# A weight-streaming decoder step: quarter units at the end, their low parts, and the final root

## The chip, the cores and the metric

The kernel runs on 8 cores of one Trainium2 chip. All cores run the same program, each on its own share of the tokens. The time is the device time of one execution, from start to end on the slowest core, in microseconds.

## The reference

One layer of a hybrid decoder is computed for 16 meta tokens and 512 prompt tokens, and for 8 sample tokens with caches of 128 keys:

```python
hn = rms_norm(h, norm1_g);  b, c, xc, q, k, v = split(hn @ w_in)
yc = rms_norm(b * conv3(c * xc), conv_norm_g)
ya = rms_norm(sliding_window_attention(rope(q), rope(k), v, sinks), attn_norm_g)
h  = h + concat(yc, ya) @ w_out
h  = h + (silu(hn2 @ w_gate) * (hn2 @ w_up)) @ w_down      # hn2 = rms_norm(h, norm2_g)
y  = h * rsqrt(mean(h * h) + 1e-6) * final_norm_g
```

All of it is fp32: `D_MODEL` 2048, `D_FF` 5632. The new keys, values and convolution rows are outputs too. A core owns 64 prompt tokens and one sample token. With the two tokens ahead of them it carries 67 rows, of which the last 65 are its output `y`.

## The kernel before

Each core reads every weight once, 184 units of 1 MB. A unit holds four 128x512 tiles, so that an SBUF partition has 2048 numbers of it. Units 0 to 35 are `w_in`, 36 to 51 `w_out`, 52 to 139 `w_gate` and `w_up`, and 140 to 183 `w_down`: 11 units for each of the four 512-column parts of the output. SP issues the transfers into a ring of ten landing buffers `raw`. It issues unit n once TensorE is done with unit n - 10 (`unit_done`).

A product in fp32 precision is made of three fp32r products. ScalarE rounds a unit (`hi`: `w_hi`, line 637, or lines 633 for a quarter). The rest, `raw - w_hi`, is the low part `w_lo`: VectorE makes 1664 of the 2048 columns (line 854), GpSimd the last 384 (line 1128). TensorE then runs three matmuls per tile, lines 418 to 420: high by high, high by low, low by high. TensorE waits for VectorE ahead of a unit's first tile and for GpSimd ahead of its fourth.

The units in `FINE` go in quarters: unit 0 and units 175 to 183 (`LAST - 8` on). There each tile is a transfer of its own with its own semaphore, ScalarE rounds it by itself (line 633), VectorE makes the low parts of tiles 0, 2 and 3 (line 849), and GpSimd that of tile 1 (`POOL_TILE`). The functions `hi_parts` and `lo_parts` count how far the semaphores `hi_made` and `lo_made` have come at a tile.

The order of each engine's program is written out by hand in loops over the units. Work between them hangs on unit numbers. For each 512-column part c of the output, VectorE adds the down projection to `h1` (line 1027, `residual2`) and multiplies by the final gain into `x_blk` (line 1030), and ScalarE squares it and sums the squares into column 8 + c of `ss` (line 656, `square_h2`). After the last part VectorE adds the four sums (line 1033), ScalarE takes the root (line 646), VectorE the reciprocal (line 1106). VectorE then scales columns 0 to 1279 (line 1108) and SP stores them. ScalarE scales the other 768 (line 828) and stores them on its own queue. Each `store` is two transfers, of 64 rows and of 1 row (lines 363 and 364).

The automatic table loads of ScalarE stand where a function needs another table than the one that is loaded. Names of tiles stand in the rows without numbers at their end: `h` is `h1`, `f_hi` the high part of the hidden layer.

## Time and profile before

| | us |
|---|---|
| median of 3 runs | 627.64 |
| lowest and highest | 626.53, 629.22 |
| the profiled execution's own time | 627.16 |
| its span, slowest core (core 2) | 625.6 |
| spans of the eight cores | 618.2 to 625.6 |
| TensorE busy | 559.6 (89%) |
| VectorE, ScalarE, GpSimd busy | 454.4, 401.2, 476.4 |
| weights and other reads from HBM | 196.17 MB, 316 GB/s over the span |

The page comes from one execution and one core, the slowest. Engine names in rows are PE (TensorE), PEld (its weight loads), DVE (VectorE), ACT (ScalarE), POOL (GpSimd) and SP (the queue of SyncE). A line number names the line of the kernel that issued the instruction. Ends of matmuls are modelled, so two starts are a better measure than one duration. Starts are counted from the start of the span. The idle time in brackets is that of the engine before the instruction, with what ended it.

### The profile page before, as it was taken

What the parts mean: (1) busy time and instruction counts of PE and PEld (TensorE: products, weight loads), DVE (VectorE), ACT (ScalarE), POOL (GpSimd) and SP (SyncE); (2) the same over time, 40 slices, a digit from 0 to 9 for tenths busy, and PEclk for the clock granted to TensorE, in tenths of its full rate; (3) what the DMA queues carried; (4) which work ended last, traced back from release to release, by engine and by line L of the source; (5) the groups of instructions that cost most, each with busy time, mean ns of one, the idle gap of its engine ahead of it and who ended that gap; (6) DMA issues with size and microseconds to landing.
All of it is one profiled execution on the core that took longest, in us unless ns stands there. A gap on an engine that the chain in (4) does not pass through costs nothing.

```text
span 625.6 us, 7864 instructions; the slowest of 8 cores (618.2 to 625.6 us)
## 1 busy us (share of the span) xinstructions
PE 559.6 (89%) x2450; PEld 324.7 (52%) x2450; DVE 454.4 (73%) x361; ACT 401.2 (64%) x358; POOL 476.4 (76%) x219
## 2 busy tenths in 40 slices
PE   3897998899899999998999999899898998989693
PEld 2564565566456565654545555455454544545352
DVE  3999979979689998656666666656666665576961
ACT  4664668776588776666666666666666656667742
POOL 2762673977798399888888888988888887898750
PEclk9898999999899999999999999999999999999988
DMA  8999999999999999999999999999999999999921
GB/s 226 327 332 310 312 329 340 337 337 335 331 320 338 336 314 347 335 339 337 330 340 334 340 335 337 339 321 340 340 342 337 339 323 338 340 336 314 307 102 34
DMA packets 33042, 197.90 MB, mean 316 GB/s; under 512 B 4012, under 2 KB 4678, under 8 KB 10596
## 3 DMA queue, kind: packets, MB, share of 16 engines
q1 hardware_dynamic: 32408, 195.93, 94.2%
q0 software_dynamic: 368, 1.23, 0.6%
q8 instruction: 21, 0.34, 0.2%
q10 hardware_dynamic: 226, 0.24, 0.1%
q14 instruction: 19, 0.16, 0.1%
HBM read 196.17 MB, written 1.21 MB: 316 GB/s over the span
## 4 chain that ended last, share of the span: by engine, by line
PE 37%; DMA 36%; DVE 11%; ACT 6%; issue 6%; POOL 1%; SPq 0%; DVEq 0%; ACTq 0%; POOLq 0%
DMA raw<-w_ff_in 19%; DMA raw<-w_down_in 15%; PE bank L418 12%; PE bank L419 12%; PE bank L420 12%; DVE w_lo L854 6%; ACT w_hi L637 4%; DMA raw<-w_in_in 2%; POOL w_lo L1128 1%; DVE mo_lo L872 1%; DVE w_lo L849 1%; DVE rot L883 1%; PE bank L426 1%; DVE h L1027 0%; ACT mo_hi L652 0%
## 5 line engine op out<-in xcount | busy, mean ns | idle before, releaser
L1128 POOL TENSOR_TENSOR w_lo<-raw,w_hi 128x384 fp32r<-128x384 f32 (+1 forms) x184 | 445.5, 2431 | 126.9 <-ACT w_hi L637 108.6
L854 DVE TENSOR_TENSOR w_lo<-raw,w_hi 128x1664 fp32r<-128x1664 f32 x174 | 353.2, 2043 | 136.4 <-ACT w_hi L637 135.4
L637 ACT ACTIVATE w_hi<-raw 128x2048 fp32r<-128x2048 f32 x174 | 332.4, 1916 | 154.6 <-DMA raw<-w_ff_in 81.2
L418 PE MATMUL bank<-w_hi,hn_hi 128*67 128x512 f32 x352 | 139.3, 396 | 6.4 <-DVE w_lo L854 5.8
L419 PE MATMUL bank<-w_lo,hn_hi 128*67 128x512 f32 x352 | 138.5, 394 | 0.0
L420 PE MATMUL bank<-w_hi,hn_lo 128*67 128x512 f32 x352 | 138.3, 393 | 0.0
L418 PE MATMUL bank<-w_hi,x_hi 128*67 128x512 f32 (+1 forms) x160 | 66.3, 414 | 22.3 <-DVE w_lo L854 12.1
L418 PE MATMUL bank<-w_hi,f_hi 128*67 128x512 f32 x176 | 71.1, 404 | 14.3 <-DVE w_lo L854 8.3
L418 PEld LDWEIGHTS bank<-w_hi,hn_hi 128*67 128x67 f32 x352 | 48.3, 137 | 48.9 <-issue 19.4
L419 PE MATMUL bank<-w_lo,f_hi 128*67 128x512 f32 x176 | 70.2, 399 | 0.0
L420 PE MATMUL bank<-w_hi,f_lo 128*67 128x512 f32 x176 | 70.1, 398 | 0.0
L420 PEld LDWEIGHTS bank<-w_hi,hn_lo 128*67 128x67 f32 x352 | 48.3, 137 | 32.9
L419 PE MATMUL bank<-w_lo,x_hi 128*67 128x512 f32 (+1 forms) x160 | 65.2, 407 | 0.0
L420 PE MATMUL bank<-w_hi,x_lo 128*67 128x512 f32 (+1 forms) x160 | 65.1, 407 | 0.0
L419 PEld LDWEIGHTS bank<-w_lo,hn_hi 128*67 128x67 f32 x352 | 48.3, 137 | 28.7
L418 PEld LDWEIGHTS bank<-w_hi,f_hi 128*67 128x67 f32 x176 | 24.5, 139 | 40.5 <-issue 27.0
L418 PEld LDWEIGHTS bank<-w_hi,x_hi 128*67 128x67 f32 (+1 forms) x160 | 23.9, 149 | 38.4 <-issue 26.1
L420 PEld LDWEIGHTS bank<-w_hi,f_lo 128*67 128x67 f32 x176 | 24.6, 140 | 17.0 <-issue 1.0
L419 PEld LDWEIGHTS bank<-w_lo,f_hi 128*67 128x67 f32 x176 | 24.7, 140 | 13.9 <-issue 0.8
L420 PEld LDWEIGHTS bank<-w_hi,x_lo 128*67 128x67 f32 (+1 forms) x160 | 23.8, 149 | 15.2 <-issue 1.6
L419 PEld LDWEIGHTS bank<-w_lo,x_hi 128*67 128x67 f32 (+1 forms) x160 | 24.0, 150 | 13.6 <-issue 1.4
L849 DVE TENSOR_TENSOR w_lo<-raw,w_hi 128x512 fp32r<-128x512 f32 x30 | 25.7, 907 | 5.0 <-ACT w_hi L633 4.9
(147 smaller groups left out, 338.2 us busy)
## 6 DMA issues: line engine op xcount, KB each, us to landing
raw<-w_ff_in SPq DMA_DIRECT2D x88, 1024.0 KB, 23.5
raw<-w_in_in SPq DMA_DIRECT2D x35, 1024.0 KB, 20.9
raw<-w_down_in SPq DMA_DIRECT2D x35, 1024.0 KB, 24.4
raw<-w_out_in SPq DMA_DIRECT2D x16, 1024.0 KB, 13.8
raw<-w_down_in SPq DMA_DIRECT2D x36, 256.0 KB, 11.4
x_t<-x_t_in SPq DMA_DIRECT2D x4, 390.0 KB, 10.9
raw<-w_in_in SPq DMA_DIRECT2D x4, 256.0 KB, 7.9
g_fin<-g_fin_in POOLq DMA_DIRECT2D x1, 536.0 KB, 10.9
```

What stands on the lines that cost most here:

```text
L418: mm(out, hi, w[0], start=first and k == 0, stop=False)
L419: mm(out, hi, w[1], start=False, stop=False)
L420: done = mm(out, lo, w[0], start=False, stop=last and k == UK - 1)
L426: done = pe.transpose(o, src[0:rows, P * i:P * i + P], ident[0:rows, 0:rows])
L637: act.activation(w_hi[:, n % SPLIT, :], raw[:, n % RAW, :], ACT.Copy).then_inc(s.hi_made, 1)
L849: dve.tensor_tensor(w_lo[:, n % RAW, k_part(k)], raw[:, n % RAW, k_part(k)], w_hi[:, n % SPLIT, k_part(k)].bitcast(F32), ALU.subtract).the ...
L854: dve.tensor_tensor(w_lo[:, n % RAW, 0:N_DVE], raw[:, n % RAW, 0:N_DVE], w_hi[:, n % SPLIT, 0:N_DVE].bitcast(F32), ALU.subtract).then_inc( ...
L872: dve.scalar_tensor_tensor(out=out[:, i, :], in0=src[:, i, :], scalar=gain(at, i), in1=hi[:, i, :].bitcast(F32), op0=ALU.mult, op1=ALU.sub ...
L883: dve.scalar_tensor_tensor(out=rot[0:rows, i, 0:n, :], in0=x[a], scalar=rstd[0:rows, col:col + 1], in1=turn, op0=ALU.mult, op1=ALU.mult).t ...
L1128: pool.tensor_tensor(w_lo[:, n % RAW, cols], raw[:, n % RAW, cols], w_hi[:, n % SPLIT, cols].bitcast(F32), ALU.subtract).then_inc(s.lo_poo ...
```

## The change

- `FINE` shrinks to units 0, 182 and 183. Units 175 to 181 are whole again: one transfer, one rounding, 1664 columns on VectorE and 384 on GpSimd.
- In units 182 and 183 (`WHOLE`) VectorE makes all four low parts, and GpSimd has nothing to do. `lo_parts` and TensorE's waits follow.
- A root of a number that nobody uses stands in ScalarE's program at unit 150, so that the table for Sqrt is loaded there.
- The first three sums of squares are added on VectorE behind unit 179, divided by 2048 and given EPS. This `mean3` is the bias of the last root, whose input is the fourth sum alone. The sum of four in between goes.
- A `store` is one transfer of 65 rows.

```diff
--- before.py
+++ after.py
@@ -85,7 +85,8 @@
 U_END = U_DOWN + N_OUT * D_UNITS
 LAST = U_END - 1
 
-FINE = (0, *range(LAST - 8, U_END))
+WHOLE = (LAST - 1, LAST)
+FINE = (0, *WHOLE)
 POOL_TILE = 1
 X_ORDER = 12
 
@@ -125,7 +126,10 @@
 
 def lo_parts(n, k=UK - 1):
 
-    return n + (UK - 2) * fine_before(n) + ((1, 1, 2, 3)[k] if n in FINE else 1)
+    before = n + (UK - 2) * (n > 0) + (UK - 1) * sum(w < n for w in WHOLE)
+    if n in WHOLE:
+        return before + k + 1
+    return before + ((1, 1, 2, 3)[k] if n == 0 else 1)
 
 
 class Semaphores:
@@ -223,6 +227,7 @@
         self.rootf_made = sem("rootf_made")
         self.rstdf_made = sem("rstdf_made")
         self.yg_made = sem("yg_made")
+        self.sqrt_ready = sem("sqrt_ready")
         self.y_made = sem("y_made")
         self.y_made_act = sem("y_made_act")
 
@@ -249,6 +254,8 @@
         ident = sb("ident", [P, P])
         ones = sb("ones", [P, 1])
         eps = sb("eps", [P, 1])
+        unused = sb("unused", [P, 1])
+        mean3 = sb("mean3", [BLK, 1])
 
         rstd = sb("rstd", [P, 6])
         ss = sb("ss", [P, 12])
@@ -360,8 +367,7 @@
 
         def store(engine, cols):
 
-            engine.dma_start(t["y"][0:OWN, cols], y[O0:SMP, cols]).then_inc(s.y_stored, 16)
-            engine.dma_start(t["y"][OWN:OWN + 1, cols], y[SMP:BLK, cols]).then_inc(s.y_stored, 16)
+            engine.dma_start(t["y"][:, cols], y[O0:BLK, cols]).then_inc(s.y_stored, 16)
 
         def heads(a):
 
@@ -395,7 +401,7 @@
 
             sp.wait_ge(s.y_made, 1)
             store(sp, Y_DVE)
-            sp.wait_ge(s.y_stored, 4 * 16)
+            sp.wait_ge(s.y_stored, 2 * 16)
 
         @block.tensor
         def _(pe):
@@ -407,7 +413,10 @@
                     if ready:
                         pe.wait_ge(ready, k0 + k + 1)
                     if n in FINE:
-                        pe.wait_ge(*((s.lo_pool, n + 1) if k == POOL_TILE else (s.lo_made, lo_parts(n, k))))
+                        if n == 0 and k == POOL_TILE:
+                            pe.wait_ge(s.lo_pool, 1)
+                        else:
+                            pe.wait_ge(s.lo_made, lo_parts(n, k))
                     elif k == 0:
                         pe.wait_ge(s.lo_made, lo_parts(n))
                     elif k == N_DVE // CHUNK:
@@ -817,12 +826,16 @@
                         gate(r)
                     if n == ff_end(r, True) + 2 + AHEAD:
                         hidden_hi(r)
+                if n == U_DOWN + 10:
+                    act.activation(unused[:, :], eps[:, :], ACT.Sqrt).then_inc(s.sqrt_ready, 1)
                 for c in range(N_OUT - 1):
                     if n == U_DOWN + D_UNITS * (c + 1) + AHEAD:
                         square_h2(c)
             square_h2(N_OUT - 1)
             act.wait_ge(s.ssf_made, 1)
-            root(5, ss[0:BLK, 3:4], D_MODEL, s.rootf_made)
+            act.wait_ge(s.h2_squared, N_OUT)
+            act.activation(rstd[0:BLK, 5:6], ss[0:BLK, 11:12], ACT.Sqrt, bias=mean3[:, :], scale=1.0 / D_MODEL
+                           ).then_inc(s.rootf_made, 1)
 
             act.wait_ge(s.rstdf_made, 1)
             act.activation(y[:, Y_ACT], y[:, Y_ACT], ACT.Copy, scale=rstd[0:BLK, 5:6]).then_inc(s.y_made_act, 1)
@@ -843,7 +856,7 @@
                     for k in range(UK):
                         if n == 0:
                             x_low(k)
-                        if k == POOL_TILE:
+                        if n == 0 and k == POOL_TILE:
                             continue
                         dve.wait_ge(s.hi_made, hi_parts(n, k))
                         dve.tensor_tensor(w_lo[:, n % RAW, k_part(k)], raw[:, n % RAW, k_part(k)],
@@ -1097,10 +1110,14 @@
                 for c in range(N_OUT - 1):
                     if n == U_DOWN + D_UNITS * (c + 1) - 1 + AHEAD:
                         residual2(c)
+                if n == U_DOWN + D_UNITS * (N_OUT - 1) + 2 * AHEAD:
+                    dve.wait_ge(s.h2_squared, N_OUT - 1)
+                    dve.tensor_reduce(mean3[:, :], ss[0:BLK, 8:11], AX.X, ALU.add).then_inc(s.dve_step, step.up())
+                    settle()
+                    dve.tensor_scalar(mean3[:, :], mean3[:, :], 1.0 / D_MODEL, EPS, ALU.mult, ALU.add
+                                      ).then_inc(s.ssf_made, 1)
             residual2(N_OUT - 1)
 
-            dve.wait_ge(s.h2_squared, N_OUT)
-            total(3, 8, s.ssf_made)
             dve.wait_ge(s.rootf_made, 1)
             dve.wait_ge(s.yg_made, N_OUT)
             dve.reciprocal(rstd[0:BLK, 5:6], rstd[0:BLK, 5:6]).then_inc(s.rstdf_made, 1)
@@ -1154,7 +1171,8 @@
                                    ).then_inc(s.yc_squared, 1)
 
             for n in range(U_END):
-                lo(n)
+                if n not in WHOLE:
+                    lo(n)
                 if n < KT // UK:
 
                     four = x_t[:, UK * n:UK * n + UK, :]
```

VectorE's program from the middle of the last output part to the end, before the change. The 1664-column rows are whole units, the 512-column rows quarters, `h<-bank,h` is the residual of an output part:

```order
L854 TENSOR_TENSOR w_lo<-raw,w_hi 128x1664 x10
L849 TENSOR_TENSOR w_lo<-raw,w_hi 128x512 x3
L1027 TENSOR_TENSOR h<-bank,h 67x512
L1030 TENSOR_TENSOR x_blk<-h,g_fin 67x512
L849 TENSOR_TENSOR w_lo<-raw,w_hi 128x512 x24
L1027 TENSOR_TENSOR h<-bank,h 67x512
L1030 TENSOR_TENSOR x_blk<-h,g_fin 67x512
L1033 TENSOR_REDUCE ss<-ss 67x1
L1106 RECIPROCAL rstd<-rstd 67x1
L1108 TENSOR_SCALAR x_blk<-x_blk,rstd 67x1280
```

The same place after the change, where the lines have other numbers (`mean` is `mean3`):

```order
L867 TENSOR_TENSOR w_lo<-raw,w_hi 128x1664 x11
L1040 TENSOR_TENSOR h<-bank,h 67x512
L1043 TENSOR_TENSOR x_blk<-h,g_fin 67x512
L867 TENSOR_TENSOR w_lo<-raw,w_hi 128x1664 x4
L1115 TENSOR_REDUCE mean<-ss 67x1
L1117 TENSOR_SCALAR mean<-mean 67x1
L867 TENSOR_TENSOR w_lo<-raw,w_hi 128x1664 x2
L862 TENSOR_TENSOR w_lo<-raw,w_hi 128x512 x8
L1040 TENSOR_TENSOR h<-bank,h 67x512
L1043 TENSOR_TENSOR x_blk<-h,g_fin 67x512
L1123 RECIPROCAL rstd<-rstd 67x1
L1125 TENSOR_SCALAR x_blk<-x_blk,rstd 67x1280
```

Twenty-seven quarter pieces have become seven whole pieces and eight quarters, and the sum has moved from the end to a place between units 179 and 180.

ScalarE's program at its end, before the change (`dump,ss<-h` is the square with its sum, `rstd<-ss,eps` the root):

```order
L656 ACTIVATE dump,ss<-h 67x512
L637 ACTIVATE w_hi<-raw 128x2048 x9
L633 ACTIVATE w_hi<-raw 128x512 x8
L656 ACTIVATE dump,ss<-h 67x512
L633 ACTIVATE w_hi<-raw 128x512 x28
L656 ACTIVATE dump,ss<-h 67x512
L646 ACTIVATE rstd<-ss,eps 67x1
L828 ACTIVATE x_blk<-x_blk,rstd 67x768
L363 DMA y_out<-x_blk 64x768
L364 DMA y_out<-x_blk 1x768
```

And after the change:

```order
L665 ACTIVATE dump,ss<-h 67x512
L646 ACTIVATE w_hi<-raw 128x2048 x11
L665 ACTIVATE dump,ss<-h 67x512
L646 ACTIVATE w_hi<-raw 128x2048 x5
L642 ACTIVATE w_hi<-raw 128x512 x8
L665 ACTIVATE dump,ss<-h 67x512
L837 ACTIVATE rstd<-ss,mean 67x1
L841 ACTIVATE x_blk<-x_blk,rstd 67x768
L370 DMA y_out<-x_blk 65x768
```

Seven units' quarters have become whole pieces here too, the root reads the last sum directly, and one transfer follows where two did.

## Rows read from the trace of the kernel before

**Rows 1.** The page: granted TensorE clock in 40 slices, in tenths.
```profile
PEclk9898999999899999999999999999999999999988
```

**Rows 2.** Cores: span in us and mean granted clock.
```profile
core 0: 618.2 us, clock 0.990
...
core 2: 625.6 us, clock 0.980
```

**Rows 3.** The page's costliest groups: ScalarE's rounding pieces.
```profile
L637 ACT ACTIVATE w_hi<-raw 128x2048 fp32r<-128x2048 f32 x174 | 332.4, 1916 | 154.6 <-DMA raw<-w_ff_in 81.2
```

**Rows 4.** Windows of core 2: us, busy by engine (count), clock, DMA share, GB/s.
```profile
543.80:574.90 31.10, 28.41 (x120) 15.71 (x119) 19.98 (x13) 19.90 (x12) 27.08 (x11) 1.00 0.98 329
574.90:597.10 22.20, 16.08 (x64) 8.70 (x62) 20.32 (x22) 15.31 (x27) 18.89 (x7) 0.91 0.97 309
594.30:600.20 5.90, 5.80 (x14) 3.28 (x15) 2.88 (x3) 1.56 (x3) 4.82 (x4) 0.51 0.75 259
620.80:625.60 4.80, 0.00 (x0) 0.00 (x0) 0.00 (x0) 0.02 (x1) 0.00 (x0) 0.50 0.46 111
```

**Rows 5.** Timeline of core 2 at unit 174: start, duration, instruction, idle before.
```profile
575.10 1.92 ACT L637 ACTIVATE w_hi<-raw 128x2048 fp32r<-128x2048 f32 x1 [0.91 <-DMA raw<-w_down_in]
...
577.12 1.89 DVE L854 TENSOR_TENSOR w_lo<-raw,w_hi 128x1664 fp32r<-128x1664 f32 x1 [0.94 <-ACT w_hi L637]
...
579.16 0.42 PE L418 MATMUL bank<-w_hi,f_hi 128*67 128x512 f32 x1
...
581.97 0.40 PE L418 MATMUL bank<-w_hi,f_hi 128*67 128x512 f32 x1
```

**Rows 6.** ScalarE's L637 from 480 us on, cores 1 and 2: first and last start.
```profile
L637 ACT ACTIVATE w_hi<-raw x32: 1912/1916/1926, 479.2 to 575.5; 128x2048 fp32r<-128x2048 f32 x32
...
L637 ACT ACTIVATE w_hi<-raw x31: 1913/1917/1924, 480.4 to 575.1; 128x2048 fp32r<-128x2048 f32 x31
```

**Rows 7.** Timelines of core 2; last, core 0's wait of TensorE for GpSimd.
```profile
564.94 2.73 POOL L1128 TENSOR_TENSOR w_lo<-raw,w_hi 128x384 fp32r<-128x384 f32 x1 [0.70 <-ACT w_hi L637]
...
564.90 1.89 DVE L854 TENSOR_TENSOR w_lo<-raw,w_hi 128x1664 fp32r<-128x1664 f32 x1 [1.54 <-ACT w_hi L637]
...
586.50 7.76 POOL L1128 TENSOR_TENSOR w_lo<-raw,w_hi 128x512 fp32r<-128x512 f32 x1 [3.20 <-ACT w_hi L633]
...
585.23 7.91 DVE L849 TENSOR_TENSOR w_lo<-raw,w_hi 128x512 fp32r<-128x512 f32 x13
...
594.40 0.67 PE L418 MATMUL bank<-w_hi,f_hi 128*67 128x512 f32 x1 [4.71 <-POOL w_lo L1128]
...
PE bank L418 <- POOL w_lo L1128: 2.3, 1, 2.3
```

**Rows 8.** Core 2 after the last matmul: timelines by engine, and SP's wait.
```profile
615.98 0.69 DVE L1027 TENSOR_TENSOR h<-bank,h 67x512 f32<-67x512 f32 x1 [7.13 <-PE bank L420]
...
617.35 0.19 ACT L656 ACTIVATION_READ_ACCUMULATOR dump<-h 67x1 f32 x1
617.87 1.28 ACT L646 ACT_TABLE_LOAD   x1 [0.33 <-DVE ss L1033]
619.16 0.29 ACT L646 ACTIVATE rstd<-ss,eps 67x1 f32<-67x1 f32 x1
...
621.55 0.88 ACTq L364 DMA_DIRECT2D y_out<-x_blk  x1
...
621.49 0.44 SPq L364 DMA_DIRECT2D y_out<-x_blk  x1
...
SPq L398 <- DMA y_out<-x_blk: 3.4, 1, 3.4
```

**Rows 9.** ScalarE's timeline of core 2, 160 to 216 us: table loads and squares.
```profile
160.28 1.28 ACT L646 ACT_TABLE_LOAD   x1
...
207.12 0.64 ACT L656 ACTIVATE dump<-h 67x512 f32<-67x512 f32 x1
...
215.35 1.28 ACT L745 ACT_TABLE_LOAD   x1 [0.51 <-DVE rstd L1090]
```

## The prediction

> **What bounds the kernel now.** I read the page's row of granted clock and the list of cores first, then the costliest groups, then windows, waits and timelines of the last 50 us. The core that sets the time is core 2: span 625.6 us, against 618.2 for core 0 [rows 2]. Its clock row is 9 tenths until the last slices, where it falls [rows 1]. All cores run the same program, so the reader should ask what core 2 has that core 0 lacks.
>
> Up to unit 174 the weight stream is the bound. ScalarE's rounding piece (L637) waits mostly for DMA, 154.6 us over 174 pieces [rows 3], and between 543.8 and 574.9 us the DMA share is 0.98 at 329 GB/s [rows 4]. One unit then takes this course on core 2 [rows 5]: ScalarE rounds unit 174 from 575.10 (that is when it has landed), VectorE makes the low part from 577.12, TensorE starts at 579.16 and reaches the next unit at 581.97. So TensorE starts 4.06 us after a whole unit has landed and spends 2.81 us on it. Units land every 3.1 us: on core 1, 32 pieces start between 479.2 and 575.5, or 96.3/31 = 3.11 us; on core 2 it is 94.7/30 = 3.16 [rows 6].
>
> After unit 174 the bound is another. The nine last units come as quarters, and GpSimd makes the whole second quarter's low part. On core 2 VectorE runs 13 quarter pieces from 585.23 for 7.91 us with no gap, and GpSimd's piece that begins at 586.50 takes 7.76 us, where its smaller piece beside a whole VectorE piece takes 2.73 [rows 7]. TensorE waits 4.71 us for it [rows 7]. After that idle time the granted clock stands at 0.51 between 594.3 and 600.2, its lower level of 1.2 GHz, for 14 matmuls [rows 4]: 5.90/14 = 0.42 us each against 2.81/12 = 0.234 in rows 5, so 14 x 0.19 = 2.6 us. Stall and clock together are 7.3 us. Core 0 waits 2.3 us for GpSimd [rows 7] and shows 0.99 for the whole span; of the 7.4 us between the two spans [rows 2], 2.4 of wait and 2.6 of clock are this.
>
> **Units 175 to 181 go back to whole units.** Twenty-eight quarter pieces on ScalarE become 7 whole ones, 21 on VectorE become 7, and GpSimd's seven second quarters become seven 384-column pieces. I take them to run as units before 175 do. What is released is the long GpSimd piece. What comes in its place is latency: a quarter can be multiplied before its unit is complete, a whole unit cannot. So I count from landing, not from the old end.
>
> Rounding of unit 174 starts at 575.5 on core 1 and at 575.1 on core 2 [rows 6]. Seven more units at 3.11 to 3.16 us take 21.8 to 22.1; I take 22.0, so unit 181 starts its rounding at 597.5 and 597.1. TensorE starts it 4.06 later and then has units 181, 182 and 183 to do, 3 x 2.81 = 8.43, plus some 0.2 until the last result is out: 12.7 us. VectorE's residual (L1027) follows 0.1 behind. That puts it at 575.5 + 22.0 + 12.8 = 610.3 on core 1 and 609.9 on core 2, where it was at 615.98 [rows 8]. The slowest of eight cores lies above the typical one; single stretches of seven units scatter around the mean by about a microsecond, and I add 0.3: 610.6. First term: 615.98 - 610.6 = -5.4 us.
>
> **Units 182 and 183 without GpSimd.** VectorE makes four quarters each. The 13 pieces in 7.91 us give 0.61 us a quarter [rows 7]. Its 8 quarters take 4.9 us and start when unit 181's piece is done and GpSimd's 384-column piece has had its turn, 2.73 after the rounding of 181 ended. Counting from the start of 181's rounding: 1.92 + 2.73 + about 0.1 = 4.8; unit 182 is ready by 7.2, and TensorE comes to its last quarter at 4.06 + 2.81 + 2.1 = 9.0; unit 183 is ready by 9.7 and its last quarter is wanted at 11.8. Two microseconds of cover each; cost 0. If the cover went, each late quarter would show one for one.
>
> What a rule says of the pair of engines: a row shows GpSimd held 7.76 us over a dozen VectorE pieces [rows 7]. The Trainium skill ("SBUF — State Buffer", section "Who interferes with whom") says that a VectorE instruction with two SBUF inputs and a GpSimd instruction that reads SBUF share an exclusive read port, and that issue order decides who blocks. By that, GpSimd would be through after one piece, and the wait would be under a microsecond; the trace shows the port passed from one VectorE piece to the next, so the rows decide.
>
> **The root at the end.** Today: square's accumulator is read from 617.35 for 0.19, then a sum on VectorE, a table load of 1.28 from 617.87, and the root at 619.16 [rows 8]. Afterwards the first three squares' mean waits in the bias, and the root can start one hop after the accumulator, 617.54 + 0.1 = 617.64 on this clock. Second term: 619.16 - 617.64 = -1.5 us. This needs Sqrt's table to stay loaded. The rows say it does: the load at 160.28 is for a root, squares and copies follow until 207.12, and the next load is Silu's at 215.35 [rows 9]. At unit 150 the dummy root costs ScalarE 1.28 + 0.3 where it idles 154.6/174 = 0.9 us per unit [rows 3]; one unit comes 0.7 us late there, and the idle time of the next unit makes it good. The two small VectorE instructions behind unit 179 stand where VectorE idles 0.94 us before a unit [rows 5]; a sum with its two hops fits between 617.54 and 617.87 today, 0.33 [rows 8], so two such take under 0.7. Both places cost 0; without cover they would cost 0.7 each. Queued behind the new wait for three squares are the low parts of units 180 to 183, for which TensorE waits, but the third square stands behind unit 176, three units and 9 us earlier.
>
> **One store per queue.** The trace has no 65-row store. Each queue loses a second issue: 0.44 us on SP, 0.88 on ScalarE, which ends at 622.43 [rows 8]. SP then waits 3.4 us for the bytes [rows 8]. Lower bound: the last transfer starts 0.9 earlier, -0.9. Upper bound: the 65 rows don't spread as 64 did. If 5 rows fall to a way that had 4, a quarter more of 3.4 us is +0.9. I take the middle moved up a little, +0.2, since the long bulk stores and not the single row are nearest to the end.
>
> The Trainium skill ("DMA: Bandwidth & Descriptors", section "Why a DMA increments its semaphore by 16 and not by 1") has the largest number up to 16 that divides the rows as the number of engines: 16 for 64 rows, 13 for 65. That speaks against this edit. By it five rows fall to an engine that had four and the edit costs +0.9 less what the missing issue gives; no row here shows it, and the sum by it would stay within the bounds above.
>
> **Sum.** -5.4 - 1.5 + 0.2 = -6.7 on the profiled execution, which took 627.16 us with a span of 625.6 (the 1.6 us around it are left alone): 620.5 us. That execution lies 0.5 us below the median of 627.64, so the forecast for a median lies between 620.5 and 621; I keep 620.5, as the long GpSimd wait differs between executions.
>
> **Rivals.**
> *B, the long wait moves.* GpSimd's piece of unit 181 is followed by eight VectorE quarters without a gap, the same picture as at 586.50. Were it passed over, it would end at 1.92 + 2.0 + 4.9 + 0.9 = 9.7 us after the landing; TensorE wants it at 4.06 + 2.1 = 6.2: a stall of 3.5 us, and up to 2.7 for the clock. Time 624.0 to 626.7. For it: the ops stand back to back. Against it: where VectorE and GpSimd start together, as at 564.90 and 564.94, GpSimd is through 2.73 later, and at unit 174, which was followed by quarters that were ready, TensorE did not wait for it [rows 5, 7]. Chance 0.12.
> *C, arrival decides.* In the stretch with quarters the stream gives 309 GB/s, not 329 [rows 4]. I lay that on the quarters. If it is the cores' common end instead, seven units take 7 x 3.14 x 329/309 = 23.4 us, and the end moves by 1.4; with slightly uneven cores 622 to 623. Chance 0.2.
> *D, slower: the store.* 65 rows that go out over one way. From 620.8 to the end the 16 ways are busy 0.46 of 4.8 us [rows 4], 2.2 us each; on one way that is 35 us, and the time 620.3 + 35 - 3.4 = about 652. It decides from fewer than 5 ways on; with 5 ways (13 rows each instead of 4) the bytes take 3.4 x 13/4 = 11 us at worst and the time is 628. For it: 65 doesn't divide as 64 does, and the lone row goes out today as one piece of 5 KB. Against: no row. Chance 0.04.
> *E, the table does not stay.* Each square behind a root would load anew; at the end the square and the root load once each, and the second term becomes +1.3 - 0.2: time 623.3. Against it stand rows 9. Chance 0.02.
>
> **How the numbers follow.** The forecast has 0.62. About 0.5%, 3.1 us, is what a measurement of this kernel tells from no change, so faster means below 624.5. Faster: 0.62 + 0.2 + 0.02 and a third of B, 0.04: 0.88. Same: the rest of B, 0.08, and 0.01 of D: 0.09. Slower: 0.03. Range: downward the store's lower bound (-1.1 against my value) and the 0.3 for the slowest core, 618.8, with a little for the scatter of seven units 618.2; upward case C and the near end of B, 624.2.
>
> **What would show it.** In the profile after: the whole pieces of ScalarE count 181 and no GpSimd piece after unit 174 over 3.3 us (B fails); TensorE at full clock from unit 175 to the end on all cores; L1027's successor at 609 to 611 us; spans of the eight cores within 4 us where they lay within 7.4; the root 0.1 us behind the accumulator, no table load in the last 30 us, one near 490 us; last issue to end of span 4.3 to 5.4 us. It is wrong if a core shows the lower clock before its last matmul, if GpSimd is waited for over 1 us, or if the store phase is beyond 6 us.

## The result, and the profile after

The changed kernel took 620.45 us, the median of 4 runs (620.24 to 621.9). In the same session the kernel before took 628.43, the median of 4 (626.53 to 629.76). The ratio is 0.9882, with a 95% interval of 0.9852 to 0.9913: faster by 1.2%. In medians that is 8.0 us. The two profiled executions lie closer together: 627.16 against 621.9 us, or 5.3. The rest is where they fell: the profiled execution of before lies 1.3 us below its median, that of after 1.4 above. What follows is worked out on the profiled pair, and on means over its eight cores.

The cores of the changed kernel; core 5 is now the slowest, and [rows 2] have the same view of the kernel before:
```profile
core 0: 615.4 us, clock 0.988
...
core 5: 620.3 us, clock 0.985
```
The spans run from 615.4 to 620.3, 4.9 us apart, where they lay 7.4 apart. The slowest core moved by 5.3, core 0 by 2.8.

Of the page of the changed kernel: the granted clock in 40 slices, the costliest piece of ScalarE (busy us and mean ns of one, then idle time ahead of it and what ended it), and the packets of ScalarE's queue (q10):
```profile
PEclk9898999999999999999999999999999999999998
...
q10 hardware_dynamic: 222, 0.24, 0.1%
...
L646 ACT ACTIVATE w_hi<-raw 128x2048 fp32r<-128x2048 f32 x181 | 345.7, 1916 | 168.0 <-DMA raw<-w_ff_in 82.2
```
The fall of the clock ahead of the end that [rows 1] show is gone; only the last slice, in which TensorE has finished, is lower. ScalarE rounds 181 whole pieces where [rows 3] had 174: units 175 to 181 are whole again.

Windows of core 5 (us, busy time by engine with the count, granted clock, DMA share, GB/s), as [rows 4] have them for core 2 before: unit 174 to 181, from there to the last result, and the stores:
```profile
578.80:599.70 20.90, 19.84 (x82) 10.52 (x81) 13.76 (x12) 13.95 (x9) 18.25 (x8) 1.00 0.93 314
599.70:612.70 13.00, 12.91 (x55) 7.20 (x53) 9.22 (x10) 6.08 (x9) 5.00 (x2) 1.00 0.08 30
615.90:620.30 4.40, 0.00 (x0) 0.00 (x0) 0.14 (x1) 0.18 (x1) 0.00 (x0) 0.50 0.44 121
```
TensorE is busy for 32.75 of the 33.9 us up to the last result, all at full clock. Before, it was busy for 16.08 of the 22.2 us behind unit 174, and 0.51 of the clock was granted in a part of the rest [rows 4].

Timelines of core 5 (start, duration, instruction, idle time ahead of it): ScalarE's table load near unit 150, unit 174, then units 181 to 183 on the three engines that make them, and the way from the last residual to the stores:
```profile
504.19 1.28 ACT L830 ACT_TABLE_LOAD   x1
...
578.74 1.92 ACT L646 ACTIVATE w_hi<-raw 128x2048 fp32r<-128x2048 f32 x1 [1.32 <-DMA raw<-w_down_in]
...
599.72 1.92 ACT L646 ACTIVATE w_hi<-raw 128x2048 fp32r<-128x2048 f32 x1 [0.52 <-DMA raw<-w_down_in]
...
614.14 0.19 ACT L665 ACTIVATION_READ_ACCUMULATOR dump<-h 67x1 f32 x1
614.42 0.30 ACT L837 ACTIVATE rstd<-ss,mean 67x1 f32<-67x1 f32 x1
...
616.15 0.56 ACTq L370 DMA_DIRECT2D y_out<-x_blk  x1
...
598.10 0.14 DVE L1115 TENSOR_REDUCE mean<-ss 67x1 f32<-67x3 f32 x1
598.35 0.15 DVE L1117 TENSOR_SCALAR mean<-mean 67x1 f32<-67x1 f32 x1
599.30 1.89 DVE L867 TENSOR_TENSOR w_lo<-raw,w_hi 128x1664 fp32r<-128x1664 f32 x1 [0.81 <-ACT w_hi L646]
...
603.74 5.72 DVE L862 TENSOR_TENSOR w_lo<-raw,w_hi 128x512 fp32r<-128x512 f32 x8
612.77 0.69 DVE L1040 TENSOR_TENSOR h<-bank,h 67x512 f32<-67x512 f32 x1 [3.31 <-PE bank L429]
...
599.35 5.35 POOL L1145 TENSOR_TENSOR w_lo<-raw,w_hi 128x384 fp32r<-128x384 f32 x2 [0.29 <-ACT w_hi L646]
...
616.11 0.34 SPq L370 DMA_DIRECT2D y_out<-x_blk  x1
```
The last residual (L1040) stands at 612.77 where L1027 stood at 615.98 [rows 8]. The root stands 0.09 behind the accumulator, with no sum and no table load between, where it stood 1.62 behind it in [rows 8]. GpSimd's two last pieces take 5.35 together, 2.7 each, although VectorE works beside them without a break; the 7.76 of [rows 7] has no counterpart.

The waits of the same core from 574 us on, and SP's at the end (us in total, times, longest):
```profile
PE bank L427 <- DVE w_lo L867: 1.7, 4, 0.8
...
SPq L404 <- DMA y_out<-x_blk: 3.6, 1, 3.6
```
On this core TensorE waits for VectorE's whole pieces, under a microsecond each (1.15 at most, on core 6), and on no core for GpSimd; in [rows 7] it waits 4.71 us for GpSimd.

The account of the eight cores, means from the traces. "174" is the start of ScalarE's rounding of unit 174, "residual" that of the last L1027 or L1040, and "scaled y" the end of the later of the two scalings. "The end" is the start of the last instruction, 0.05 us ahead of the end of the span:

| us | before | after | difference |
|---|---|---|---|
| start of the span to 174 | 574.2 | 575.1 | +0.9 |
| 174 to residual | 38.42 | 34.33 | -4.1 |
| residual to scaled y | 4.84 | 3.31 | -1.5 |
| scaled y to the end | 4.76 | 4.17 | -0.6 |
| span | 622.3 | 617.0 | -5.3 |

On the slowest cores alone (core 2, then core 5) the same steps give +3.64, -6.85, -1.53 and -0.56, together -5.3. All of the gain lies behind unit 174; how early a core comes to unit 174 varies by some microseconds between cores and executions, and that is most of the scatter in whole times. So the experiments below are read by stretches of the trace first, by whole times where several runs are there. In some executions two or more neighbouring cores ran at a mean clock of 0.95 or less and came late to unit 174, the profiled ones of tail_only, units_only, two_stores, rows64 and thirteen among them, and without these (the ratios to before leave out only the slowest) the medians are 617.8 us for before on the chip of the first four experiments, 613.7 for units_only, 613.9 for short_fine, 610.3 for quarters_no_pool (three executions), 613.2 for tail_only (two) and 614.65 for after_again (three).

### The profile page after: what moved, and what is told of

Same layout as the page of the kernel before. It is cut to its first block, busy times and chain, and to the rows that moved or that the text cites. A ratio compares the mean times of both kernels' runs of the same rounds, so it can differ in the third digit from the quotient of the medians.

```text
span 620.3 us, 7761 instructions; the slowest of 8 cores (615.4 to 620.3 us)
## 1 busy us (share of the span) xinstructions
PE 561.7 (91%) x2450; PEld 322.9 (52%) x2450; DVE 448.1 (72%) x350; ACT 399.4 (64%) x338; POOL 478.9 (77%) x217
## 4 chain that ended last, share of the span: by engine, by line
DMA 41%; PE 38%; DVE 9%; ACT 6%; issue 4%; SPq 0%; DVEq 0%; ACTq 0%
DMA raw<-w_ff_in 20%; DMA raw<-w_down_in 16%; PE bank L427 13%; PE bank L429 12%; PE bank L428 12%; DVE w_lo L867 6%; DMA raw<-w_in_in 6%; ACT w_hi L646 5%; DVE mo_lo L885 1%; DVE rot L896 1%; PE bank L435 1%; ACT mo_hi L661 0%; DVE f_tok L1028 0%; DVE score L999 0%; DVE k_r L901 0%
## 5 line engine op out<-in xcount | busy, mean ns | idle before, releaser
L867 DVE TENSOR_TENSOR w_lo<-raw,w_hi 128x1664 fp32r<-128x1664 f32 x181 | 365.1, 2029 | 150.5 <-ACT w_hi L646 149.6
L646 ACT ACTIVATE w_hi<-raw 128x2048 fp32r<-128x2048 f32 x181 | 345.7, 1916 | 168.0 <-DMA raw<-w_ff_in 82.2
L427 PEld LDWEIGHTS bank<-w_hi,hn_hi 128*67 128x67 f32 x352 | 48.3, 137 | 54.8 <-issue 26.8
L427 PEld LDWEIGHTS bank<-w_hi,x_hi 128*67 128x67 f32 (+1 forms) x160 | 24.2, 152 | 39.1 <-issue 26.9
L427 PE MATMUL bank<-w_hi,mo_hi 128*67 128x512 f32 x64 | 26.0, 406 | 3.3 <-DVE w_lo L867 2.4
```

The costliest lines, as they stand in the source:

```text
L427: mm(out, hi, w[0], start=first and k == 0, stop=False)
L646: act.activation(w_hi[:, n % SPLIT, :], raw[:, n % RAW, :], ACT.Copy).then_inc(s.hi_made, 1)
L867: dve.tensor_tensor(w_lo[:, n % RAW, 0:N_DVE], raw[:, n % RAW, 0:N_DVE], w_hi[:, n % SPLIT, 0:N_DVE].bitcast(F32), ALU.subtract).then_inc( ...
```

## Experiments

They ran on other chips than the pair above, where the kernel before took 618.7 us (median of 31 executions, beside the first four experiments), 620.5 (of 7, beside nine_no_pool, after_again, last_five and square_late) and 617.7 (one, beside gaps, thirteen, two_stores and rows64). Theory 1: the loss before was GpSimd's long piece beside quarters, with the stall and the lower clock that follow. Theory 2: the loss was the stream of small transfers. The table holds what the traces showed, as means over the eight cores; the texts below refer to it. "Last landing" is that of the last weights after the start of 174; "long piece" is the longest low part that GpSimd makes behind unit 174; "lower clock" is the time for which the granted clock stood at its lower level (0.50) behind unit 174.

| kernel | 174 to residual (longest of the cores) | last landing | long piece | lower clock | residual to scaled y | scaled y to end |
|---|---|---|---|---|---|---|
| before | 38.42 (40.88) | 29.3 | 6.3 | 3.8 | 4.84 | 4.76 |
| after | 34.33 (34.80) | 26.8 | 3.0 | 0 | 3.31 | 4.17 |
| after_again | 34.17 (34.69) | 26.9 | 3.1 | 0 | 3.31 | 4.18 |
| units_only | 33.90 (34.32) | 26.6 | 3.0 | 0 | 5.19 | 4.76 |
| short_fine | 33.88 (34.51) | 26.7 | 3.1 | 0 | 4.84 | 4.76 |
| quarters_no_pool | 32.24 (32.63) | 29.0 | 2.7 | 0 | 4.84 | 4.77 |
| tail_only | 38.03 (40.33) | 29.2 | 5.8 | 3.8 | 3.31 | 4.18 |
| square_late | 35.64 (37.59) | 29.1 | 6.5 | 1.3 | 4.84 | 4.77 |
| gaps | 39.43 (41.26) | 29.0 | 7.0 | 4.7 | 4.84 | 4.81 |
| nine_no_pool | 32.25 (32.57) | 29.0 | 2.7 | 0 | 3.31 | 4.17 |
| last_five | 33.11 (33.85) | 27.6 | 3.0 | 0 | 3.31 | 4.18 |
| two_stores | 33.65 (34.65) | 26.6 | 3.0 | 0 | 3.31 | 4.80 |
| rows64 | 34.11 (35.52) | 26.7 | 2.9 | 0 | 3.31 | 4.75 |

**units_only: the units alone.** Root and stores as before.
```diff
-FINE = (0, *range(LAST - 8, U_END))
+WHOLE = (LAST - 1, LAST)
+FINE = (0, *WHOLE)
...
-                        if k == POOL_TILE:
+                        if n == 0 and k == POOL_TILE:
                             continue
...
-                lo(n)
+                if n not in WHOLE:
+                    lo(n)
```


> The kernel before with the part on the units alone: units 175 to 181 whole, 182 and 183 in quarters with all low parts on VectorE; the root and the two-transfer stores stay as before. Theory 1 (the long GpSimd piece beside quarters, with the clock that falls behind its stall, was what the slowest core lost): the stretch from the last whole piece of unit 174 to the last residual falls from 38.3 us (mean of the cores) to 34.3, and the time from 628.4 to 622.5, the end part keeping its 9.7 us. Theory 2 (small transfers slow the stream, 309 against 329 GB/s): the same kernel gains, but by 2 us only, 626.4, since 7 of 9 quarter units are gone from the stream.

Measured: 614.0 us, median of 10, ratio to before 0.9939 [0.9901, 0.9976]; 174 to residual 33.90. The end of the kernel is as before, but for one thing: from the residual to scaled y it takes 5.19, not 4.84. VectorE sits idle for 2.19 us ahead of the reciprocal on every core, as core 7's timeline of this kernel shows, and the reciprocal starts 0.52 behind the root's end, where it is 0.17 in the changed kernel:
```profile
609.56 0.16 DVE L1113 RECIPROCAL rstd<-rstd 67x1 f32<-67x1 f32 x1 [2.19 <-ACT rstd L653]
```
The cause of the 0.35 is open. The two-way split of the change is otherwise clean: from 174 to the residual the units bring 4.5 us here, 4.1 in the headline pair.

**quarters_no_pool: nine units stay in quarters, but GpSimd has none of them.** This tells theory 1 from theory 2, since the 36 small transfers stay and only the second quarter's low part moves, from GpSimd to VectorE.
```diff
 (units_only)
-WHOLE = (LAST - 1, LAST)
+WHOLE = tuple(range(LAST - 8, U_END))
```


> Units 175 to 183 stay in quarters, 36 small transfers, but VectorE makes all four low parts of each, GpSimd none; root and stores as before. Theory 1: the GpSimd piece is gone, so the gain of units_only is there without whole transfers: TensorE follows 4.5 us behind the last landing, 622.5 to 623.5, no core with the lower clock before its last matmul. Theory 2: the stream stays slow, so 626 to 628.

Measured: 616.13 us, median of 10, ratio 0.9919 [0.9877, 0.9962]. By the medians given with the account it is 610.3, against 617.8 for before and 613.7 for units_only. 174 to residual is 32.24, which is 6.2 less than before (5.8 less than in tail_only, which has the old quarters on the same chip) and 1.7 less than with whole units. No core shows the lower clock behind unit 174. Core 7's timeline of VectorE in this kernel:
```profile
575.57 13.05 DVE L856 TENSOR_TENSOR w_lo<-raw,w_hi 128x512 fp32r<-128x512 f32 x21
...
589.34 7.16 DVE L856 TENSOR_TENSOR w_lo<-raw,w_hi 128x512 fp32r<-128x512 f32 x11 [0.72 <-ACT w_hi L640]
...
599.08 0.69 DVE L1034 TENSOR_TENSOR h<-bank,h 67x512 f32<-67x512 f32 x1 [2.58 <-PE bank L427]
```
and its windows, from unit 174 on:
```profile
567.10:595.00 27.90, 27.67 (x121) 16.13 (x120) 25.97 (x38) 23.64 (x38) 4.65 (x2) 1.00 0.86 280
595.00:599.20 4.20, 3.98 (x18) 2.10 (x16) 1.61 (x4) 0.70 (x2) 0.00 (x0) 1.00 0.00 0
```
VectorE makes all quarters and is busy 25.97 of 27.9 us; TensorE is busy 27.67. So with GpSimd out of the way TensorE has next to nothing to wait for. In the kernel before, TensorE's idle time behind its first matmul of unit 174 is 4.5 us in the mean of the cores, 3.3 of it for GpSimd; here it is 0.1. Half of the 3.8 us at the lower clock is up to 1.9 more: an estimate of up to 6.3 for the 6.2 measured. From [rows 5] alone one gets the same number: 4.06 us until TensorE starts unit 174, and 10 units of 2.81 make 32.2. Theory 1 holds. Theory 2 is right that quarters slow the stream: the last weights land 29.0 us after 174 against 26.6 to 26.9 with whole units, so 2.3 us later. But that lateness is hidden, since a quarter is multiplied before its unit is complete: from the last landing to the residual it is 3.3 us with quarters, 7.5 with whole units before the last two. The part of the change that goes back to whole units cures the long piece, but pays 1.7 to 2.1 us that the other cure does not.

**short_fine: units 175 to 181 whole, GpSimd keeps its share of 182 and 183.**
```diff
-FINE = (0, *range(LAST - 8, U_END))
+FINE = (0, LAST - 1, LAST)
```


> The kernel before with the quarters of units 175 to 181 made whole and nothing else: GpSimd still makes the second quarter of units 182 and 183. Theory 1: GpSimd arrives at unit 182 straight from its own piece and takes turns with VectorE (1.7 us each), both quarters are ready before TensorE wants them: the same as units_only within 0.5 us, 622.5. Rival: any GpSimd piece beside quarters without a gap is passed over, then 1 to 4 us above units_only.

Measured: 616.57 us, median of 10, ratio 0.9947 [0.9913, 0.998]; 174 to residual 33.88 against 33.90 for units_only. GpSimd's pieces take their turn here, as each starts together with VectorE's or right after one of its own: its two quarters take 1.73 to 1.76 us each on every core, and the longest piece of the table is one of its 384-column ones. Taking GpSimd out of the last two units was worth nothing in that place.

**tail_only: units as before, the root and the stores changed.**
```diff
 (before)
+                if n == U_DOWN + 10:
+                    act.activation(unused[:, :], eps[:, :], ACT.Sqrt).then_inc(s.sqrt_ready, 1)
...
-            root(5, ss[0:BLK, 3:4], D_MODEL, s.rootf_made)
+            act.activation(rstd[0:BLK, 5:6], ss[0:BLK, 11:12], ACT.Sqrt, bias=mean3[:, :], scale=1.0 / D_MODEL
+                           ).then_inc(s.rootf_made, 1)
...
-            engine.dma_start(t["y"][0:OWN, cols], y[O0:SMP, cols]).then_inc(s.y_stored, 16)
-            engine.dma_start(t["y"][OWN:OWN + 1, cols], y[SMP:BLK, cols]).then_inc(s.y_stored, 16)
+            engine.dma_start(t["y"][:, cols], y[O0:BLK, cols]).then_inc(s.y_stored, 16)
```


> The kernel before with the end alone changed: the table for the root loaded at unit 150, the first three sums in the bias, one transfer of 65 rows per queue; quarters as before. From the last residual's start to the end of the span 7.5 us where it was 9.6: 628.4 - 2.1 = 626.3. If the end part were hidden behind something, as a late transfer, 628.

Measured: 619.2 us, median of 10 (610.87 to 640.23; 613.2 by the medians given with the account), ratio 0.9942 [0.9898, 0.9987]. The trace parts it cleanly: residual to scaled y -1.53, scaled y to end -0.58, and 174 to residual 38.03 with the long piece and the lower clock still there. The two halves of the change don't touch each other.

**nine_no_pool: quarters_no_pool with the new root and stores.** The version that the first results pointed to.
```diff
 (after)
-WHOLE = (LAST - 1, LAST)
+WHOLE = tuple(range(LAST - 8, U_END))
```


> The changed kernel with its nine last units in quarters, all low parts of them on VectorE, and the new end part. Theory 1 (quarters are good, the GpSimd piece among them was bad): as in quarters_no_pool the last residual starts 32.2 us after the rounding of unit 174 (mean of cores; 34.3 in the changed kernel), and the new end part adds 7.5: 2.1 us below the changed kernel in the same call. Theory 2 (whole transfers are what gained): 1.5 to 2 us above the changed kernel.

> The changed kernel, unchanged, on this chip: last residual 34.3 us after the rounding of unit 174 begins, 7.5 us from there to the end, about 1.3% below the kernel before.

after_again is the changed kernel itself, on the same chip. Measured: nine_no_pool 612.57 us, median of 4 (611.1 to 612.68), ratio to before 0.9862 [0.9823, 0.9902]; after_again 615.44, median of 4 (612.55 to 622.07), 0.9884 [0.9823, 0.9946]. By the medians given with the account the difference is 2.1 us (614.65 less 612.57), as expected. The intervals of the two ratios overlap, so on whole times alone it is not settled. The stretch is: 174 to residual is 32.11 to 32.57 on the eight cores of nine_no_pool, 33.06 to 34.69 on those of after_again, 33.72 to 34.80 in the headline trace. No core of the one reaches a core of the other, and the rest of the end is equal. Core 5 of nine_no_pool, its VectorE at the end:
```profile
579.88 8.51 DVE L862 TENSOR_TENSOR w_lo<-raw,w_hi 128x512 fp32r<-128x512 f32 x14
...
594.03 7.82 DVE L862 TENSOR_TENSOR w_lo<-raw,w_hi 128x512 fp32r<-128x512 f32 x12 [0.83 <-ACT w_hi L642]
603.52 0.69 DVE L1040 TENSOR_TENSOR h<-bank,h 67x512 f32<-67x512 f32 x1 [1.67 <-PE bank L429]
```
VectorE's run of 14 quarters is as dense as the 13 of [rows 7], 0.61 us each, and now GpSimd has nothing to do beside it.

**last_five and thirteen: how many units in quarters.**
```diff
 (after)
-WHOLE = (LAST - 1, LAST)
+WHOLE = tuple(range(LAST - 4, U_END))     # last_five
+WHOLE = tuple(range(LAST - 12, U_END))    # thirteen
```


> The changed kernel with units 179 to 183 in quarters on VectorE instead of 182 and 183. Read in the trace: the last whole unit is 178, which lands four units of 3.1 us after 174, TensorE starts 4.06 later and has 6 units of 2.79 to do: 12.4 + 4.1 + 16.7 + 0.3 = 33.5 us from the rounding of 174 to the last residual, between 34.3 (last whole unit 181) and 32.2 (last whole unit 174). If arrival and not the last whole unit set the end, it would be 32.2 as with nine quarters or less.

> The changed kernel with units 171 to 183 in quarters on VectorE, instead of 182 and 183. With nine such units the last whole one set the end (4.1 + 10 x 2.79 + 0.3 = 32.3 us, measured 32.25 in the mean) and the last landing came 3.3 us ahead of the residual. With thirteen the last whole unit asks for less than the landing does, so the end follows the last landing by 3 us, and the four more quarter units put that landing 0.2 us each later: span as with nine units or up to 1 us longer. If quarters kept paying, 1 us shorter than with nine.

Measured, one execution each (last_five 612.58 us, thirteen 614.62): last_five has 33.11 from 174 to residual, between 34.2 for two units and 32.25 for nine. For thirteen the count must begin at unit 170, ahead of its quarters: 45.40, against 44.39 for nine_no_pool, 45.68 for last_five and 46.6 to 46.9 for the changed kernel. TensorE's own work from there is 4.06 + 14 x 2.81 = 43.4, so thirteen has 2.0 us more than that, and nine 1.0. It is arrival that decides with thirteen: its residual follows the last landing by 3.0. The more units go in quarters, the later the last landing: 26.8 us after 174 with two, 27.6 with five, 29.0 with nine, 31.7 with thirteen. Nine has the shortest stretch of the four counts in the mean; that it beats thirteen is not shown, as the cores of nine spread from 43.6 to 45.5 and those of the one trace of thirteen from 43.4 to 47.5.

**square_late: does ScalarE's wait let the long piece come about?** ScalarE's timeline of the kernel before, core 2, between units 176 and 177:
```profile
576.92 4.26 ACT L633 ACTIVATE w_hi<-raw 128x512 fp32r<-128x512 f32 x8
584.59 0.63 ACT L656 ACTIVATE dump<-h 67x512 f32<-67x512 f32 x1 [3.41 <-DVE h L1027]
...
585.22 5.30 ACT L633 ACTIVATE w_hi<-raw 128x512 fp32r<-128x512 f32 x10
```
ScalarE waits 3.41 us for the third residual, and the quarters behind it then come in a bunch. In this kernel that square comes four units later.
```diff
-                    if n == U_DOWN + D_UNITS * (c + 1) + AHEAD:
+                    if n == U_DOWN + D_UNITS * (c + 1) + AHEAD + 4 * (c == 2):
```


> The kernel before with the square of the third output part moved from behind unit 176 to behind unit 180 on ScalarE. Theory: ScalarE's wait of 3.4 us for VectorE's residual at unit 176 piles up units 177 to 180, and the pile makes VectorE run 12 quarter pieces without a gap, over which GpSimd waits up to 7.8 us. Without that wait GpSimd goes on taking turns: longest GpSimd piece after unit 174 under 3.3 us, no lower clock before the end, last residual about 35 us after the rounding of 174. Rival: quarters pass GpSimd over in any case, and the pieces of 6 to 8 us stay.

Measured, one execution: 616.28 us beside 620.54 for before. The expectation fell. ScalarE's wait is gone, but GpSimd's longest piece is 5.6 to 7.6 us, as it was. 174 to residual still fell by 2.8, to 35.64; that lies near the 35 expected, though not for the reason given there. Core 5: GpSimd's and VectorE's timelines:
```profile
581.96 11.85 POOL L1128 TENSOR_TENSOR w_lo<-raw,w_hi 128x512 fp32r<-128x512 f32 x4 [2.78 <-ACT w_hi L633]
...
579.65 7.90 DVE L849 TENSOR_TENSOR w_lo<-raw,w_hi 128x512 fp32r<-128x512 f32 x13
```
TensorE's wait on that core (in total, times, longest):
```profile
PE bank L418 <- POOL w_lo L1128: 1.9, 1, 1.9
```
VectorE's run of 13 quarters is there again, 7.90 us without a gap, and GpSimd arrives in its middle. What the square changed is how long TensorE waits for that piece: 1.0 us in the mean of the cores instead of 3.3, and the lower clock came to 1.3 us in the mean instead of 3.8. So in this trace the wait of ScalarE made the stall longer and did not make the long piece.

**gaps: a small instruction between VectorE's quarters.** If GpSimd is passed over only while VectorE's two-input pieces follow each other directly, a one-column reciprocal between them, which reads one small tile, might let it in.
```diff
+        gap = sb("gap", [P, 3 * 9])
...
                                           ).then_inc(s.lo_made, 1)
+                        if n:
+                            at = 3 * (n - (LAST - 8)) + (0, 0, 1, 2)[k]
+                            dve.reciprocal(gap[:, at:at + 1], ones[:, :]).then_inc(s.dve_step, step.up())
```


> The kernel before with a reciprocal of one column, 0.16 us, on VectorE behind each quarter's low part in units 175 to 183; it has only one SBUF input. Theory: GpSimd is passed over as long as VectorE's two-input pieces follow each other without a gap; at the first gap it gets through. Then no GpSimd piece after unit 174 takes over 3 us, no core has the lower clock before its end, and the last residual starts 33 to 35 us after the rounding of unit 174 (38.4 in the kernel before). Rival: GpSimd's piece is slow beside quarters for another reason and pieces of 5 to 8 us stay.

Measured, one execution: 621.93 us beside 617.73 for before; GpSimd's longest pieces 5.8 to 8.5 us, 174 to residual 39.43. The expectation fell: GpSimd was not let in between the quarters, and the end is 1.0 us later than before. Core 6's timelines of VectorE and GpSimd:
```profile
586.53 0.66 DVE L851 TENSOR_TENSOR w_lo<-raw,w_hi 128x512 fp32r<-128x512 f32 x1
587.12 0.15 DVE L856 RECIPROCAL gap<-ones 128x1 f32<-128x1 f32 x1
587.19 0.66 DVE L851 TENSOR_TENSOR w_lo<-raw,w_hi 128x512 fp32r<-128x512 f32 x1
587.78 0.15 DVE L856 RECIPROCAL gap<-ones 128x1 f32<-128x1 f32 x1
587.92 1.60 DVE L851 TENSOR_TENSOR w_lo<-raw,w_hi 128x512 fp32r<-128x512 f32 x1
...
581.16 12.88 POOL L1133 TENSOR_TENSOR w_lo<-raw,w_hi 128x512 fp32r<-128x512 f32 x4 [3.26 <-ACT w_hi L634]
```
and TensorE's wait on it:
```profile
PE bank L419 <- POOL w_lo L1133: 4.8, 1, 4.8
```
The next quarter starts 0.07 us behind the reciprocal's start and as the quarter ahead of it ends, so the reciprocal did not open a gap. The quarter at 587.92 shows a real one: it starts 0.73 behind the one ahead instead of 0.66, takes 1.60 us instead of 0.66, and GpSimd's long piece (581.16, 7.82 us) ends 1.06 after its start.

**two_stores and rows64: which part of the store was worth 0.6.** two_stores has the two transfers of before in the changed kernel. rows64 has one transfer of 64 rows per queue and leaves the sample token's row of y unwritten.
```diff
 (after)
-            engine.dma_start(t["y"][:, cols], y[O0:BLK, cols]).then_inc(s.y_stored, 16)
+            engine.dma_start(t["y"][0:OWN, cols], y[O0:SMP, cols]).then_inc(s.y_stored, 16)
+            engine.dma_start(t["y"][OWN:OWN + 1, cols], y[SMP:BLK, cols]).then_inc(s.y_stored, 16)   # two_stores alone
```


> The changed kernel with each store split again into 64 rows and 1 row. From the scaled output to the end of the span it is 4.17 us in the changed kernel and 4.76 in the one before. If the store is what shortened it, 4.76 comes back here; if something else in the end part did, it stays at 4.2.

> The changed kernel with one store of 64 rows per queue; the sample token's row of y is left out of the output. If 65 rows go out over 13 engines and cost something against 64 rows over 16, as the prediction's term had it (up to +0.9), the end falls below 4.17 us, to 3.7 or less. If the fewer engines cost nothing and the second issue was the whole price, it stays at 4.1 to 4.2.

Measured, one execution each (619.52 and 618.49 us): from scaled y to the end 4.80 us with two transfers per queue and 4.75 with 64 rows alone, so the second transfer costs 0.05. Neither branch of the expectation for rows64 came. With the 65-row transfer of the changed kernel it is 4.17, so with that form itself the end comes 0.6 us sooner than with the 64-row one. SP's issue on core 0 of rows64:
```profile
603.94 0.59 SPq L370 DMA_DIRECT2D y_out<-x_blk  x1
```
SP's wait there:
```profile
SPq L404 <- DMA y_out<-x_blk: 3.9, 1, 3.9
```
and SP's issues on core 0 of two_stores:
```profile
609.70 0.59 SPq L370 DMA_DIRECT2D y_out<-x_blk  x1
610.34 0.44 SPq L371 DMA_DIRECT2D y_out<-x_blk  x1
```
The 64-row issue takes 0.59 where the 65-row one of the changed kernel took 0.34, and the wait is 3.9 against 3.6. In the mean of the cores the first packet leaves 1.22 us after the start of SP's issue with 64 rows and 0.79 with 65; behind ScalarE's issue it is 2.25 and 1.62. From the first packet to the last it is 2.30 and 2.46 us on SP's queue, 1.85 and 1.91 on ScalarE's: the 65 rows start sooner, and the transfer itself is not shorter.

## Why the prediction came out as it did

**The whole-time number.** 620.5 was worked out for the profiled execution, and that took 621.9: the sum -6.7 was -5.3 there. That the median, 620.45, lies on the forecast comes in part from the profiled runs, which fell 1.3 below and 1.4 above their medians. That part is luck. The terms are what can be checked.

**First term, -5.4: mis-sized, measured -3.2** (612.77 - 615.98). The step that failed is the first one, the rounding of unit 174 "at 575.5 on core 1 and at 575.1 on core 2": on the slowest core of after it started at 578.74, 3.2 us after the 575.5 that the sum was counted from. The change hardly touches that stretch, and over the eight cores the start moved by 0.9 only. I took the arrival of one execution for a fixed point, where it scatters by more than this (572.4 to 575.5 over the cores before, 573.7 to 578.7 after), and the 0.3 us added for the slowest core was far too little for it. The steps behind it came out: seven units in 21.0 us on that core and 21.5 in the mean of cores (22.0 taken), and 13.05 from the rounding of unit 181 to the residual (12.8 taken). From unit 174 on, the prediction has 34.8; the cores took 34.33.

**What the reading was right about.** The loss before was GpSimd's long piece, with the stall and the clock behind it: quarters_no_pool moves nothing but the low parts that GpSimd made, and gains 6.2. The price of whole units, latency, was in the count as well (12.7 us from landing), but I never asked what quarters without GpSimd would do. Its number stood in the same rows, 4.06 + 10 x 2.81 = 32.2.

**Units 182 and 183 at no cost: right.** short_fine and units_only differ by 0.02 us. VectorE had both units ready 9.74 after the rounding of 181 (603.74 + 5.72 - 599.72), with 9.7 worked out, and TensorE did not wait for L862.

**Second term, -1.5: right.** Residual to scaled y fell from 4.84 to 3.31, in tail_only as in the whole change, and the root stands 0.09 behind the accumulator (0.1 predicted). The table stayed: no load in the last 110 us. The cover held for the two small VectorE instructions at 598.10 and 598.35, behind which VectorE still idled 0.81 us. The dummy root's load came at 504.19 instead of near 490; the rounding of the next unit followed it at 505.59 without idle time, where the units come 3.0 apart, so it was late by some 0.3 at most and nothing later shows it.

**Third term, +0.2 with bounds -0.9 and +0.9: wrong in sign, measured -0.6.** The mechanism was wrong too. I gave the lower bound to the missing second issue; that is worth 0.05 (4.80 against 4.75). And I took from five rows on an engine a price of up to 0.9; what counted is when the first packet leaves, which the sum did not have. That rows spread differently is true: the trace has 16 + 1 completion writes per queue with two transfers (64 rows and 1), and 13 with one of 65 rows; the small queue's packets fell from 226 to 222. By the Trainium skill ("DMA: Bandwidth & Descriptors", section "Why a DMA increments its semaphore by 16 and not by 1") the number of engines is the largest up to 16 that divides the rows, so 13: on this the trace agrees. The +0.9 that I had drawn from it did not come: with 13 completions the bytes took 0.16 us longer on SP's queue and 0.06 on ScalarE's.

**The rule on the port.** In the prediction I set the Trainium skill's "SBUF — State Buffer", section "Who interferes with whom", against the row of 7.76 us, and let the row decide. That the two contend, the trace agrees: a VectorE quarter takes 1.1 to 1.8 us beside a GpSimd piece that gets in, and 0.68 without. That the wait would be one piece, the runs do not bear out: in before, square_late and gaps one GpSimd piece on each core takes 5.4 to 8.5 us over some ten two-input VectorE pieces. The same section says that a VectorE instruction with at most one SBUF input, outside its two-port modes, does not contend with GpSimd. No run here tests that: gaps put such ones between the quarters, but they opened no gap.

**Rivals.** B, the long wait moves to unit 181, did not occur: the piece of unit 181 was through in its turn, 602.0 to 604.7, though eight quarters followed without a gap. C, arrival: seven units took 21.5 and not 23.4; the slow stream went with the quarters, as I had laid it: last landings 2.3 us later with nine units in quarters show that there is such a cost. D, a slow store: the opposite. E, the table reloaded: no.

**Signs.** Right: 181 whole pieces, no GpSimd piece over 3.3 us behind unit 174 (3.29 at most, on core 2), full clock up to the last matmul on all cores, no table load at the end. Missed: the residual on the slowest core at 612.77, not at 609 to 611 (607.9 to 609.5 on the other seven); spans 4.9 apart, not 4; the table load at 500 to 504, not near 490; from the last issue to the end 4.15 in the mean, below the 4.3 to 5.4.

## What to carry to other kernels

Where a piece on one engine takes four times its usual time (here 6 to 8 us beside 1.7), take that engine out and keep the rest, before you change the tiling around it: here that was worth 6.2 us, the retiling 4.1. Count the last stretch twice, once by arrival and once by the work of the engine that ends it, and choose the point at which the two are nearest; here that is about nine units in quarters, where TensorE's idle time behind unit 174 is 0.1 us. And make a forecast for a stretch from its own first event: what lies ahead of it may scatter by more than the change is worth.

## What the runs showed of the hardware

GpSimd's turn beside VectorE. When both start together, GpSimd's 384-column piece is through in 2.7 us beside a VectorE piece of 1.89, in each trace. A GpSimd quarter that starts right behind a piece of its own takes 1.7 us (both of short_fine, on every core), and VectorE's quarters beside it take up to 1.8 instead of 0.68. When a GpSimd quarter arrives in the middle of a run of two-input quarters that VectorE starts 0.60 us apart, it is passed over: 7.76 us in [rows 7], a mean over cores of 6.3 before, 6.5 in square_late, 7.0 in gaps. Without GpSimd's piece the same VectorE run takes 0.61 to 0.62 us per quarter as well, so in that run VectorE did not pay for the sharing.

What ends the wait is the first break in VectorE's run, however small. This is how the run of 13 in [rows 7] ends on core 2:
```profile
593.29 3.20 DVE L849 TENSOR_TENSOR w_lo<-raw,w_hi 128x512 fp32r<-128x512 f32 x2 [0.16 <-ACT w_hi L633]
```
After 0.16 us of idle time these two quarters take 1.6 us each, and GpSimd's piece ends at 594.26, 0.97 after the first of them began. On each of the eight cores of before, the first quarter that starts later than 0.60 behind the one ahead (0.65 to 1.20) takes 1.2 to 1.7 us, and GpSimd's piece ends 0.6 to 1.2 us after its start. So the long piece is about as long as what is left of the run when it arrives, and 1 us more. Why a piece that starts together with VectorE's or behind its own is let in at once is open: no run moved the arrival alone.

TensorE's clock. On core 2 before, the wait of 4.71 us ended at 594.40; the granted clock fell to the lower level at 593.2 and was back at 600.1 us. In before, tail_only, square_late and gaps each core with a wait of 4.1 us or more fell to it. Between 1.9 and 3.5 us like waits went either way: with 2.29 us core 2 of tail_only fell and core 0 of before did not, and in square_late cores 0 and 6 (1.95 and 1.93 us) were at the lower level for 3.4 us, core 5 (1.94 us) not at all. With no wait over 1.2 us behind unit 174, in after, quarters_no_pool and nine_no_pool, no core showed the lower level up to its last matmul.

The store. One transfer of 65 rows started sooner (first packet 0.79 against 1.22 us after the start of SP's issue, 1.62 against 2.25 on ScalarE's queue), and with it the kernel's end came 0.6 us sooner than with one of 64 rows, on 13 completions instead of 16. What makes it start sooner is open; only these two row counts were run.
